# Mixture of experts on TensorE: weights become the streamed operand, and four experts share three passes of 128 rows

## The chip, the cores and the metric

The kernel runs on one core of one Trainium2 chip. The metric is the device time of one execution in microseconds (us). The median of three executions of the kernel before is 2482.52 us (2482.31 to 2486.16).

## What is computed

Two layers of a bidirectional encoder over 1024 tokens of width 1024, all in float32. Each layer has a mixing part (differential attention, latent attention and pooling) and then a mixture of experts: the router picks two of 32 experts for each token, and each expert is a SwiGLU block with a hidden width of 256. The change touches only this last part:

```python
def _hier_moe(h, wg, bg, we, be, w_gate, w_up, w_down):
    ...
    def expert_block(args):
        xb, e = args
        return (jax.nn.silu(xb @ w_gate[e]) * (xb @ w_up[e])) @ w_down[e]
    ...
    y = jnp.zeros((t + 1, d), jnp.float32).at[slot_tok].add(ys.astype(jnp.float32) * slot_w[:, None])
```

`w_gate` and `w_up` are 1024 x 256 for each expert and `w_down` is 256 x 1024, so each of the three is 1 MB in float32. 2048 assignments (1024 tokens, two experts each) are spread over 32 experts, 64 on average.

## The kernel before

Each of the five engines has a program written by hand, and semaphores order them. A layer has three phases with a barrier behind each: phase 1 (normalisation and the first projection), phase 2 (attention, output projection, router logits) and phase 3 (the experts). Phase 3 is the subject here.

An expert has room for 96 tokens (`CAP`). Phase 3 walks over the 32 experts, four to a loop step, and each expert goes through the same stages:

- VectorE compares ranks with slot numbers (`onehot`), TensorE multiplies the result with a small table (`slot_ids`, L896), and VectorE turns that into 96 row numbers for the gather and the scatter. An empty slot gets row 0 for the gather and a number out of bounds for the scatter.
- GpSimd issues an indirect DMA that gathers the 96 rows of `h_dram` (L598).
- TensorE transposes them, eight blocks of 128 columns (`turn_rows`, L904), into the banks PA and PB, from which ScalarE and VectorE copy them to `gT`.
- TensorE computes gate and up (`up_matmuls`, L911). The stationary operand is a 128 x 128 block of the expert's weights and the moving one is `gT[:, k, :]`, 96 columns. There are 2 matrices x 2 halves x 8 blocks of k, so 32 matmuls. The result lies with hidden units on partitions.
- ScalarE applies Silu, VectorE multiplies by up (`hh`).
- TensorE computes down (`down_matmuls`, L918): `hh` is stationary (96 columns), and the weights move, 512 columns at a time, in four matmuls.
- ScalarE and VectorE copy a half each to `Y`, and GpSimd issues the scatter to `y_dram` (L604).

A float32 matmul makes two instructions (weight load and matmul, each twice) and so two matmul rows in the trace. A transpose makes one.

SyncE loads the weights of an expert into one of four slots (a fifth serves the last expert): when `down_full` says that a slot's expert is done, it issues gate, up and down of the expert four further on (L592). Behind phase 3 the outputs are combined with the gates.

Two lines of phase 2 matter too, since they already use a part of TensorE's array. `scores` (L753) multiplies with 64 rows of the array for each of two maps, at rows 0 to 63 and 64 to 127. `values_mla` (L788) multiplies with 64 columns, and two heads write partitions 0 to 63 and 64 to 127 of the same bank in turn:

```python
                for k in range(NT):
                    for h in range(2):
                        m = 2 * pair + h
                        t = pe.matmul(OMT[h * MV:(h + 1) * MV, pair, :], VM[:, k, m * MV:(m + 1) * MV], AT[h][:, k, :],
                                      start=(k == 0), stop=(k == NT - 1))
```

Of the kernel before, what the change touches and what calls it, by code (L numbers as in the profile page):

```python
# [63 lines left out]
NLOG = NG + NE  # L64
OOB = 4096
# [38 lines left out]
class Counts:  # L104
# [22 lines left out]
    def loop(self, eng, key, first, end, by=1):  # L127
# [19 lines left out]
        'ta': 153,  # L147
        'tb': 153,
# [15 lines left out]
        'oh': 34,  # L164
        'g0': 17,
        'g1': 17,
        'w0': 24,
        'w1': 24,
        'w2': 24,
        'w3': 21,  # L170
        'w4': 3,
        'h': 32,
        'ya': 32,
        'yb': 32,
# [4 lines left out]
         'ta': 153,  # L179
         'mine': 153,  # L180
# [8 lines left out]
         'gf': 32,  # L189
         'dn': 32,  # L190
         'yf': 32,
         'small': 1},
 'dve': {'phase': 20,
         'step': 405,
         'tb': 153,
         'mine': 153,
# [16 lines left out]
         'ids': 34,  # L213
         'silu': 32,
         'up': 32,
         'dn': 32,
         'yf': 32,
# [9 lines left out]
          'ids': 34,  # L227
          'ya': 32,
          'yb': 32,
          's0': 16,  # L230
          's1': 16,
          'g0': 17,
          'g1': 17},
# [9 lines left out]
        'dn': 32,  # L243
        'xc': 8,
        'pv': 48,
        'g1': 17,
# [14 lines left out]
        'p3': {'ta': 4,  # L261
               'tb': 4,
               'oh': 4,
               'g0': 2,
               'g1': 2,
               'w0': 3,
               'w1': 3,
               'w2': 3,
               'w3': 3,
               'h': 4,  # L270
               'ya': 4,
               'yb': 4}},
 'act': {'p1': {'ta': 8, 'mine': 8, 'x': 2, 'pf': 10, 'qst': 2},
         'p2': {'ta': 22, 'mine': 22, 'biased': 16, 'max': 8, 'xup': 4},
         'p3': {'ta': 4, 'mine': 4, 'gf': 4, 'dn': 4, 'yf': 4}},
# [21 lines left out]
         'p3': {'step': 4,  # L297
                'tb': 4,
                'mine': 4,
                'ids': 4,  # L300
                'silu': 4,
                'up': 4,
                'dn': 4,
                'yf': 4}},
 'pool': {'p1': {'var': 6},
          'p2': {'var': 2},
          'p3': {'ids': 4,
                 'ya': 4,
                 'yb': 4,
                 's0': 2,  # L310
                 's1': 2,
                 'g0': 2,
                 'g1': 2}},
# [8 lines left out]
        'p3': {'dn': 4}}}  # L322


def program(nc, x, w_in, w_uq, w_ukv, pool_w, w_out, w_router, w_gate, w_up, w_down,
# [8 lines left out]
    with ctx, nc.allow_low_precision(reason="whole numbers below 2**24 become indices"):  # L334
# [31 lines left out]
        class Lay:  # L366
# [56 lines left out]
        gT = L.take(KD, CAP)  # L423
        sg, hh = L.take(2, CAP), L.take(2, CAP)
        Y = L.take(2, D)
        iota = L.take(SEQ + CAP)
        rank = L.take(NE + 2, NT)
# [5 lines left out]
        eids = L.take(4, 2).bitcast(U32)  # L433
        OH = work[:, L.at:L.at + NT * CAP].bitcast(BF16).rearrange("p (r t s) -> p r t s", r=2, t=NT)
        L.at += NT * CAP
        n = (NE + 2) * NT * 3 // 2
        cols = work[:, L.at:L.at + n].bitcast(BF16).rearrange("p (e t c) -> p e t c", e=NE + 2, t=NT)
        L.at += n
# [4 lines left out]
        c_x = [flat(wreg, i * D, (D,)) for i in range(NT)]  # L443
# [13 lines left out]
        GATE, UP = (PS[:, b * HALF:b * HALF + 2 * CAP].rearrange("p (f s) -> p f s", f=2) for b in range(2))  # L457
        DN = PS[0:CAP, SEQ:2 * SEQ]
        IDS = [PS[0:CAP, (4 + r) * HALF:(4 + r) * HALF + 3] for r in range(2)]
# [13 lines left out]
            "onehot_ready", "ids_full", "ids_ready", "gathered0", "gathered1", "gate_full", "up_full", "silu_ready",  # L473
            "h_ready", "down_full", "y_free", "ya_ready", "yb_ready", "scattered0", "scattered1",
            "w0_loaded", "w1_loaded", "w2_loaded", "w3_loaded", "w4_loaded",
            "x_combined", "x2_loaded", "cur_loaded", "held_loaded", "cy_loaded", "cx_half", "cx_ready", "cx_stored",
            "o_w", "o_onehot", "o_ids", "o_conv", "o_g", "o_t", "o_ev", "o_gu", "o_silu", "o_h", "o_dn", "o_y",
            "o_s", "o_free"]
        s = namedtuple("Semaphores", names)(*[sem(name) for name in names])
        wload = [s.w0_loaded, s.w1_loaded, s.w2_loaded, s.w3_loaded, s.w4_loaded]  # L480
# [42 lines left out]
        def overflow_tensor(pe, layer, ready, up_matmuls, down_matmuls):  # L523
            with further_blocks(pe, layer, ready, ((s.o_ids, 1), (s.o_t, 1), (s.o_gu, 1), (s.o_dn, 1))) as (e, c, b):
                pe.wait_ge(s.o_onehot, b + 1)
                for i in range(NT):
                    t = pe.matmul(IDS[0], OH[:, 0, i, :], cols[:, e, i, :], start=(i == 0), stop=(i == NT - 1))
# [9 lines left out]
                up_matmuls(slot[3][:, 0:KD * FF], GATE)  # L537
                up_matmuls(slot[3][:, KD * FF:2 * KD * FF], UP).then_inc(s.o_gu, 1)
                pe.wait_ge(s.o_h, b + 1)
                down_matmuls(slot[3][:, 2 * KD * FF:]).then_inc(s.o_dn, 1)  # L540

        def overflow_scalar(act, layer, ready):
            with further_blocks(act, layer, ready, ((s.o_silu, 1),)) as (e, c, b):
                act.wait_ge(s.o_gu, b + 1)
                act.activation(sg[:, :, :], GATE, ACT.Silu).then_inc(s.o_silu, 1)

        def overflow_vector(dve, layer, ready):
            raised = ((s.o_onehot, 1), (s.o_conv, 2), (s.o_ev, 2), (s.o_h, 1), (s.o_y, 2))
            with further_blocks(dve, layer, ready, raised) as (e, c, b):
                dve.tensor_tensor(OH[:, 0, :, :], iota[:, bass.ds((c + 1) * CAP, CAP)].unsqueeze(1).broadcast_to([P, NT, CAP]),  # L550
# [4 lines left out]
                dve.tensor_reduce(eids[0:CAP, 0, 0:1], IDS[0][:, 0:2], AX.X, ALU.add).then_inc(s.o_conv, 1)  # L555
                dve.wait_ge(s.o_conv, b * 2 + 1)
                dve.scalar_tensor_tensor(eids[0:CAP, 0, 1:2], IDS[0][:, 2:3], float(OOB), eids[0:CAP, 0, 0:1],
                                         ALU.add, ALU.add).then_inc(s.o_conv, 1)
                dve.wait_ge(s.o_t, b + 1)
                dve.tensor_copy(gT[:, 0:4, :], PA[:, 0:4 * CAP].rearrange("p (k s) -> p k s", k=4)).then_inc(s.o_ev, 1)  # L560
                dve.tensor_copy(gT[:, 4:8, :], PB[:, 0:4 * CAP].rearrange("p (k s) -> p k s", k=4)).then_inc(s.o_ev, 1)
                dve.wait_ge(s.o_silu, b + 1)
                dve.tensor_tensor(hh[:, :, :], sg[:, :, :], UP, ALU.mult).then_inc(s.o_h, 1)
                dve.wait_ge(s.o_dn, b + 1)
                for half in range(2):
                    dve.tensor_copy(Y[0:CAP, 0, half * HALF:(half + 1) * HALF],
                                    DN[:, half * HALF:(half + 1) * HALF]).then_inc(s.o_y, 1)

        def overflow_gpsimd(pool, layer, ready):
            with further_blocks(pool, layer, ready, ((s.o_g, 16), (s.o_s, 16), (s.o_free, 1))) as (e, c, b):  # L570
                pool.wait_ge(s.o_conv, b * 2 + 2)
                gather_rows(pool, 0, 0).then_inc(s.o_g, 16)
                pool.wait_ge(s.o_y, b * 2 + 2)
                scatter_rows(pool, 0, 0).then_inc(s.o_s, 16)
# [3 lines left out]
        def overflow_sync(sp, layer, ready):  # L578
            with further_blocks(sp, layer, ready, ((s.o_w, 48),)) as (e, c, b):
                sp.wait_ge(s.o_free, b + 1)  # L580
                steady(sp)
                load_expert(sp, layer, e, 3, s.o_w)
# [4 lines left out]
        def load_expert(sp, layer, e, q, landed):  # L587

            w = slot[q]
            for src, at, k in ((w_gate, 0, KD), (w_up, KD * FF, KD), (w_down, 2 * KD * FF, 2)):  # L590
                n = FF if k == KD else D
                sp.dma_start(w[:, at:at + k * n].rearrange("p (k n) -> p k n", k=k),  # L592
                             src[layer, e].rearrange("(p k) n -> p k n" if k == KD else "(k p) n -> p k n", p=P)
                             ).then_inc(landed, 16)

        def gather_rows(pool, q, r):
            steady(pool)
            return pool.indirect_dma_start(out=G[0:CAP, r, :], out_offset=None, in_=h_dram[:, :],  # L598
                                           in_offset=bass.IndirectOffsetOnAxis(ap=eids[0:CAP, q, 0:1], axis=0),
                                           bounds_check=SEQ - 1, oob_is_err=False)  # L600

        def scatter_rows(pool, q, r):
            steady(pool)
            return pool.indirect_dma_start(out=y_dram[:, :],  # L604
                                           out_offset=bass.IndirectOffsetOnAxis(ap=eids[0:CAP, q, 1:2], axis=0),
                                           in_=Y[0:CAP, r, :], in_offset=None,
# [4 lines left out]
        def _(pe):  # L611
# [12 lines left out]
            wl = [n.on(wload[r], f"w{r}", 16) for r in range(5)]  # L624
            hr, ya, yb = n.on(s.h_ready, "h"), n.on(s.ya_ready, "ya"), n.on(s.yb_ready, "yb")
# [267 lines left out]
            def slot_ids(e, r):  # L893
                pe.wait_ge(s.onehot_ready, oh.next())
                for i in range(NT):
                    t = pe.matmul(IDS[r], OH[:, r, i, :], cols[:, e, i, :], start=(i == 0), stop=(i == NT - 1))  # L896
                t.then_inc(s.ids_full, 1)

            def turn_rows(r):
                pe.wait_ge(gathered[r], gth[r].next())  # L900
                for c, bank, full, k0 in ((ta, PA, s.ta_full, 0), (tb, PB, s.tb_full, 4)):
                    pe.wait_ge(c.sem, c.next())
                    for k in range(4):
                        t = pe.transpose(bank[:, k * CAP:(k + 1) * CAP],  # L904
                                         G[0:CAP, r, k0 + k:D:KD], ident[0:CAP, 0:CAP])
                    t.then_inc(full, 1)

            def up_matmuls(w, bank):
                for f in range(2):
                    for k in range(KD):  # L910
                        t = pe.matmul(bank[:, f, :], w[:, k * FF + f * P:k * FF + (f + 1) * P], gT[:, k, :],  # L911
                                      start=(k == 0), stop=(k == KD - 1))
# [1095 lines left out]
```

## Time and profile before

| | |
|---|---|
| median of three runs | 2482.52 us |
| the profiled execution | 2483.97 us |
| its span in the trace | 2482.1 us |
| TensorE busy | 2202.3 us, 89% of the span |
| phase 3 of layer 1, first to last expert | 825 to 1206 us |
| phase 3 of layer 2, steady part | 2070 to 2420 us and a little on either side |

The profiled execution is 1.5 us above the median, and 1.9 us of it lie outside the span. In the profile PE is the matmul side of TensorE and PEld its weight loads; DVE is VectorE, ACT ScalarE, POOL GpSimd, SP SyncE. The starts of two successive rows of the timeline tell how long a burst of matmuls holds the engine; the duration column of a burst also has the pipeline's latency at its end. Shapes read stationary rows*columns, then the moving operand.

### The profile page before, as it was taken

What the parts mean: (1) busy time and instruction counts of PE and PEld (TensorE: products, weight loads), DVE (VectorE), ACT (ScalarE), POOL (GpSimd) and SP (SyncE); (2) the same over time, 40 slices, a digit from 0 to 9 for tenths busy, and PEclk for the clock granted to TensorE, in tenths of its full rate; (3) what the DMA queues carried; (4) which work ended last, traced back from release to release, by engine and by line L of the source; (5) the groups of instructions that cost most, each with busy time, mean ns of one, the idle gap of its engine ahead of it and who ended that gap; (6) DMA issues with size and microseconds to landing.
All of it is one profiled execution on the core that took longest, in us unless ns stands there. A gap on an engine that the chain in (4) does not pass through costs nothing.

```text
span 2482.1 us, 35487 instructions
## 1 busy us (share of the span) xinstructions
PE 2202.3 (89%) x12472; PEld 1485.6 (60%) x12472; DVE 1103.0 (44%) x2103; ACT 558.9 (23%) x1034; POOL 344.7 (14%) x243
## 2 busy tenths in 40 slices
PE   6999959999998799999488998699999979999991
PEld 3544525666655688888354554356656648888881
DVE  3454447766665322222134453566666652222223
ACT  1111113443433111111011111243433421111110
POOL 1121133000000111111002121500000001111110
PEclk9999969999999899999799999699999989999996
DMA  5101031211113788887521110421111157888875
GB/s 217 43 38 38 34 144 54 99 52 51 60 58 145 277 324 321 312 326 276 191 102 51 76 59 32 146 86 52 60 58 61 49 202 291 325 310 320 323 248 221
DMA packets 91905, 380.42 MB, mean 153 GB/s; under 512 B 12848, under 2 KB 14000, under 8 KB 73392
## 3 DMA queue, kind: packets, MB, share of 16 engines
q1 hardware_dynamic: 72432, 314.49, 34.3%
q0 software_dynamic: 14784, 43.53, 5.3%
q10 hardware_dynamic: 4608, 21.37, 2.1%
q8 instruction: 44, 0.72, 0.1%
q14 instruction: 37, 0.30, 0.0%
HBM read 324.83 MB, written 62.91 MB: 156 GB/s over the span
## 4 chain that ended last, share of the span: by engine, by line
issue 57%; PE 31%; POOL 7%; DMA 2%; DVE 1%; POOLq 1%; SPq 0%; ACT 0%; DVEq 0%; ACTq 0%
PE PS L911 19%; PE PS L918 9%; POOL st L1635 4%; PE PA L904 1%; PE PB L904 1%; POOL wreg L1657 1%; DMA work<-y_dram 1%; POOL wreg L1646 1%; PE PS L896 1%; POOL put L1658 1%; DMA y_dram<-work 0%; POOLq L502 0%; DMA work<-h_dram,work 0%; DVE wreg L1593 0%; DMA q_dram<-work 0%
## 5 line engine op out<-in xcount | busy, mean ns | idle before, releaser
L1635 POOL TENSOR_TENSOR st<-st,cst 128x4 f32<-128x4 f32 (+3 forms) x80 | 149.8, 1872 | 1381.8 <-DVE st L1392 497.0
L1180 DVE COPY work<-PB 128x512 f32<-128x512 f32 (+1 forms) x250 | 161.3, 645 | 269.6 <-PE PB L690 107.4
L911 PEld LDWEIGHTS PS<-work,wreg 128*128 128x128 f32 x2176 | 252.8, 195 | 18.6 <-issue 18.6
L911 PE MATMUL PS<-work,wreg 128*128 128x96 f32 x2176 | 252.4, 278 | 1.8 <-DVE work L1180 1.8
L646 PE MATMUL PS<-wreg 128*128 128x512 f32 (+2 forms) x640 | 241.2, 530 | 2.4 <-ACT wreg L987 2.4
L911 PEld LDWEIGHTS PS<-work,qreg 128*128 128x128 f32 x1920 | 219.1, 192 | 15.2 <-issue 15.2
L827 PE MATMUL PS<-wreg,work 128*128 128x512 f32 x512 | 227.5, 598 | 0.7
L911 PE MATMUL PS<-work,qreg 128*128 128x96 f32 x1920 | 218.4, 275 | 0.0
L1364 DVE CUSTOM_DVE_ANT_0 work<-PS,wreg 128x1024 f32<-128x1024 f32 x128 | 152.5, 1220 | 99.3 <-PE PS L753 97.6
L1055 ACT ACTIVATE work<-work,mn 128x1024 f32<-128x1024 f32 x128 | 146.8, 1147 | 201.5 <-DVE mn L1364 199.7
L1579 DVE TENSOR_TENSOR work<-work,PS 128x192 f32<-128x192 f32 x64 | 22.7, 354 | 367.8 <-PE PS L911 367.8
L646 PEld LDWEIGHTS PS<-wreg 128*128 128x128 f32 x640 | 119.9, 192 | 105.3 <-issue 90.6
L646 PE MATMUL PS<-wreg,work 128*128 128x512 f32 (+2 forms) x480 | 181.4, 531 | 0.0
L827 PEld LDWEIGHTS PS<-wreg,work 128*128 128x128 f32 x512 | 94.8, 190 | 122.1 <-issue 118.7
L775 PEld LDWEIGHTS PS<-qreg,work 128*128 128x128 f32 x1024 | 120.3, 192 | 42.1 <-issue 40.8
L646 PEld LDWEIGHTS PS<-wreg,work 128*128 128x128 f32 x480 | 90.1, 193 | 76.5 <-issue 65.5
L775 PE MATMUL PS<-qreg,work 128*128 128x128 f32 x1024 | 128.4, 278 | 6.5 <-ACT work L1064 6.4
L598 POOL DMA_INDIRECT work<-h_dram,work x68 | 65.8, 968 | 447.7 <-DVE work L1559 447.0
L1584 DVE COPY work<-PS 96x512 f32<-96x512 f32 x64 | 44.0, 688 | 184.2 <-PE PS L918 184.2
L918 PE MATMUL PS<-wreg,work 128*96 128x512 f32 x272 | 122.4, 592 | 0.0
L918 PE MATMUL PS<-qreg,work 128*96 128x512 f32 x240 | 108.0, 592 | 0.0
L1059 ACT ACTIVATE work<-PS,mn 128x1024 f32<-128x1024 f32 x64 | 71.3, 1114 | 162.3 <-DVE mn L1367 162.3
(192 smaller groups left out, 2809.8 us busy)
## 6 DMA issues: line engine op xcount, KB each, us to landing
wreg<-in_w_gate SPq DMA_DIRECT2D x34, 1024.0 KB, 4.9
wreg<-in_w_up SPq DMA_DIRECT2D x34, 1024.0 KB, 7.8
wreg<-in_w_down SPq DMA_DIRECT2D x34, 1024.0 KB, 10.3
qreg<-in_w_gate SPq DMA_DIRECT2D x30, 1024.0 KB, 4.9
qreg<-in_w_up SPq DMA_DIRECT2D x30, 1024.0 KB, 7.8
qreg<-in_w_down SPq DMA_DIRECT2D x30, 1024.0 KB, 10.5
out<-work SPq DMA_DIRECT2D x32, 512.0 KB, 2.6
wreg<-in_alibi SPq DMA_DIRECT2D x16, 1024.0 KB, 5.6
```

Of the source, the lines that this page charges most:

```text
L598: return pool.indirect_dma_start(out=G[0:CAP, r, :], out_offset=None, in_=h_dram[:, :], in_offset=bass.IndirectOffsetOnAxis(ap=eids[0:CAP, ...
L646: t = pe.matmul(PS[:, c * HALF:c * HALF + w], hT1[odd][:, k, :], win[:, k, c0:c0 + w], start=(k == 0), stop=(k == KD - 1))
L775: t = pe.matmul(OD[:, u, :], AT[0][:, k, :], V[:, k, u * DV:(u + 1) * DV], start=(k == 0), stop=(k == NT - 1))
L827: t = pe.matmul(OUT[half], catT[:, k, :], wo[:, k, half * HALF:(half + 1) * HALF], start=(k == 0), stop=(k == 5))
L904: t = pe.transpose(bank[:, k * CAP:(k + 1) * CAP], G[0:CAP, r, k0 + k:D:KD], ident[0:CAP, 0:CAP])
L911: t = pe.matmul(bank[:, f, :], w[:, k * FF + f * P:k * FF + (f + 1) * P], gT[:, k, :], start=(k == 0), stop=(k == KD - 1))
L918: t = pe.matmul(DN[:, half * HALF:(half + 1) * HALF], hh[:, f, :], w[:, f * D + half * HALF:f * D + (half + 1) * HALF], start=(f == 0), st ...
L1055: act.activation(E[:, m % 4, :], SC[:, m % 2, :], ACT.Exp, scale=-1.0, bias=mn[:, m:m + 1], accum_out=rs[:, m:m + 1]).then_inc(s.exp_done, 1)
L1059: act.activation(E[:, m % 4, :], S[m % 2], ACT.Exp, bias=mn[:, m:m + 1], accum_out=rs[:, m:m + 1]).then_inc(s.exp_done, 1)
L1180: t = dve.tensor_copy(dst, src)
L1364: dve.tensor_tensor_reduce(SC[:, m % 2, :], S[m % 2], bias[:, u, :], 1.0, 3.0e38, ALU.add, ALU.min, mn[:, m:m + 1]).then_inc(s.biased, 1)
L1635: pool.tensor_tensor(st[:, 2, c0:c0 + w], st[:, 1, c0:c0 + w], cst[:, K_NH:K_NH + w], ALU.pow).then_inc(s.rstd_ready, 1)
```

## The change

The order of the operands of gate and up is turned round. The tokens (`gT`) are now stationary and the weights move: one matmul takes 256 columns of gate and 256 of up together. Its output has tokens on partitions, so the hidden values have to be transposed again before down (`turn_hidden`, L990, two transposes and a copy of 128 x 256 on VectorE).

Four experts of 96 slots fill three passes of 128 rows. Pass 0 holds expert 0 and 32 slots of expert 1; pass 1 holds 64 slots of expert 1 and 64 of expert 2; pass 2 holds expert 3 and the last 32 slots of expert 2. As two experts share a pass, each matmul covers only a band of columns of the array: 64 and 64 in pass 1, and 64, 32 and 32 in passes 0 and 2. The program names the array's tile for each band: 128 rows by 64 columns at column 0 or 64, and 128 rows by 32 columns at column 64 or 96. Down uses the same bands.

```diff
+PASSES = (((0, 0, CAP, 0), (1, CAP, P, 0)),
+          ((1, 0, 64, P - CAP), (2, 64, P, 0)),
+          ((3, 0, CAP, 0), (2, CAP, P, 64)))
+NPASS = len(PASSES) * NE // GRP
+BANDS = (((0, 64), (64, CAP), (CAP, P)), ((0, 64), (64, P)), ((0, 64), (64, CAP), (CAP, P)))
...
-            def up_matmuls(w, bank):
+            def gate_up(t, g, r, later):
+                evacuated(ta, later)
+                evacuated(tb, later)
+                for x in ((0, 1), (2,), (3,))[t]:
+                    pe.wait_ge(gu_loaded[home(x, g)], gul[home(x, g)].next(2))
+                for k in range(KD):
+                    for b0, b1 in BANDS[t]:
+                        rows = slice(b0, b1)
+                        m = pe.matmul(GU[rows, :].rearrange("p (m n) -> p m n", m=2), gT[r][:, k, rows],
+                                      gate_up_of(home(expert_in(t, b0), g))[:, :, k, :],
+                                      start=(k == 0), stop=(k == KD - 1))
+                m.then_inc(s.gu_full, 1)
...
+                for half in range(2):
+                    ns = slice(half * HALF, (half + 1) * HALF)
+                    for f in range(2):
+                        for b0, b1 in BANDS[t]:
+                            rows = slice(b0, b1)
+                            m = pe.matmul(DN[rows, ns], hT[:, f, rows], down_of(home(expert_in(t, b0), g))[:, f, ns],
+                                          start=(f == 0), stop=(f == 1))
+                m.then_inc(s.down_full, 1)
...
+            def turn_hidden():
+                pe.wait_ge(s.hm_ready, hm.next())
                 for f in range(2):
...
+                    m = pe.transpose(TH[:, f, :], hh[:, f * P:(f + 1) * P], ident)
+                m.then_inc(s.th_full, 1)
...
+                def body(j, first, last):
+                    for p in range(6):
+                        t, g, r = p % 3, p // 3, p % 2
+                        gate_up(t, g, r, int(not (last and p == 5)))
+                        if not (first and p == 0):
+                            down((t + 2) % 3, (p + 5) % 6 // 3)
+                        if not (last and p >= 3):
+                            slot_ids(j * 2 + (g + 1), t, 1 - r)
+                        turn_hidden()
+                        if not (last and p >= 4):
+                            turn_rows(r)
```

Further parts of the diff: `gT` gets a second buffer, the down of a pass runs behind the gate and up of the next one, an empty slot now gets a row number out of bounds for the gather too (so it is not fetched), the weights of gate and up are released and reloaded separately from those of down, and the weights of the next layer's first projection are loaded in another order at the end of phase 3. The passes still gather and scatter one group of rows each, now of up to 128.

On TensorE, one expert stood like this in the steady loop of before (`PS` holds all results, `wreg` and `qreg` the weights, `work` the tokens):

```order
L911 MATMUL PS<-work,wreg 128x96 x32
L894 ISA
L896 ISA
L896 MATMUL PS<-work 96x3
...
L900 ISA
L904 MATMUL PA<-cst,work 128x96 x4
L904 MATMUL PB<-cst,work 128x96 x4
L941 ISA
L918 MATMUL PS<-wreg,work 96x512 x4
```

Thirty-two matmuls of 96 moving columns and four of 512 served one expert. In the changed kernel this is, for the fourth pass, gate and up (L967) and then the down (L983) of the pass before it. Of the eight k of gate and up two are shown, and of the four steps of down one:

```order
L963 REGISTER_ALU
L967 MATMUL PS<-wreg,work 64x512
L967 MATMUL PS<-wreg,work 32x512 x2
L967 MATMUL PS<-wreg,work 64x512
L967 MATMUL PS<-wreg,work 32x512 x2
...
L977 REGISTER_ALU
L983 MATMUL PS<-wreg,work 64x512
L983 MATMUL PS<-wreg,work 32x512
L983 MATMUL PS<-qreg,work 32x512
```

Each step has a matmul of 64 columns and then two of 32, each moving 512 columns, and the next step begins with 64 again. What follows on TensorE behind a pass of two bands is the down of the pass before it (L983, three bands), the numbers, the transposes of the hidden values (L990) and the rows of a later pass:

```order
L967 MATMUL PS<-wreg,work 64x512
L967 MATMUL PS<-qreg,work 64x512
L983 MATMUL PS<-wreg,work 64x512
L983 MATMUL PS<-wreg,work 32x512 x2
...
L943 REGISTER_ALU
L947 MATMUL PS<-work 128x4 x8
L990 MATMUL PS<-cst,work 128x128 x2
L954 REGISTER_ALU
L956 MATMUL PA<-cst,work 128x128 x4
L956 MATMUL PB<-cst,work 128x128 x4
```

Down no longer stands directly behind its own hidden values: it runs one pass later.

## Rows read from the trace of the kernel before

**Rows 1.** The page's head and its 40 slices (tenths busy, granted clock, DMA).
```profile
PE 2202.3 (89%) x12472; PEld 1485.6 (60%) x12472; DVE 1103.0 (44%) x2103; ACT 558.9 (23%) x1034; POOL 344.7 (14%) x243
...
PE   6999959999998799999488998699999979999991
...
PEclk9999969999999899999799999699999989999996
DMA  5101031211113788887521110421111157888875
```

**Rows 2.** Busy time of stretches of phase 3: engines, granted clock, DMA share, GB/s.
```profile
842.00:1195.00 353.00, 353.00 (x2626) 289.90 (x2625) 79.52 (x179) 50.62 (x97) 56.36 (x60) 1.00 0.85 311
2070.00:2420.00 350.00, 350.00 (x2600) 286.99 (x2599) 78.98 (x178) 49.74 (x95) 56.02 (x59) 1.00 0.84 307
900.00:1000.00 100.00, 100.00 (x755) 83.17 (x754) 21.82 (x49) 14.01 (x27) 16.14 (x17) 1.00 0.88 321
```

**Rows 3.** All waits of PE from 820 to 1207 us (total, times, longest).
```profile
PE PA L904 <- DMA work<-h_dram,work: 5.2, 1, 5.2
PE PS L911 <- DVE work L1180: 0.9, 1, 0.9
```

**Rows 4.** Timeline of PE, one expert: start us, us, what.
```profile
945.89 7.28 PE L911 MATMUL PS<-work,qreg 128*128 128x96 f32 x64
953.01 0.48 PE L896 MATMUL PS<-work 128*96 x8
953.35 0.65 PE L904 MATMUL PA<-cst,work 96*128 96x96 f32 x4
...
954.28 3.60 PE L918 MATMUL PS<-qreg,work 128*96 128x512 f32 x8
957.72 7.28 PE L911 MATMUL PS<-work,qreg 128*128 128x96 f32 x64
```

**Rows 5.** Timeline of PE in phase 2, bursts that use half the array.
```profile
458.56 1.99 PE L753 MATMUL PS<-qreg,work 64*128 64x512 f32 x8
460.48 0.66 PE L809 MATMUL PA<-cst,work 128*128 128x128 f32 x4
461.07 1.97 PE L788 MATMUL PS<-work,qreg 128*64 128x128 f32 x32
462.97 0.71 PE L817 MATMUL PA<-put,pwd 128*128 x4
```

**Rows 6.** Timeline of PE in phase 2, whole-array bursts around a half-array one.
```profile
426.36 0.60 PE L766 MATMUL PB<-cst,work 128*128 128x128 f32 x4
426.79 0.60 PE L766 MATMUL PA<-cst,work 128*128 128x128 f32 x4
427.32 1.99 PE L753 MATMUL PS<-qreg,wreg 64*128 64x512 f32 x8
429.25 2.05 PE L775 MATMUL PS<-qreg,work 128*128 128x128 f32 x16
431.13 0.60 PE L766 MATMUL PB<-cst,work 128*128 128x128 f32 x4
...
434.95 1.95 PE L775 MATMUL PS<-qreg,work 128*128 128x128 f32 x16
436.74 0.60 PE L766 MATMUL PB<-cst,work 128*128 128x128 f32 x4
```

**Rows 7.** DMA: a queue's packets, MB, share; issues with KB and us to landing.
```profile
q0 software_dynamic: 14784, 43.53, 5.3%
...
qreg<-in_w_down SPq DMA_DIRECT2D x30, 1024.0 KB, 10.5
...
work<-h_dram,work POOLq DMA_INDIRECT x68, 4.3
```

More of the change, by code:

```diff
@@ L163 @@
         'mask': 1,
[L164 to L174, printed above, removed]
+        'oh': 24,
+        'g0': 12,
+        'g1': 12,
+        'gu0': 16,
+        'gu1': 16,
+        'gu2': 16,
+        'gu3': 8,
+        'gu4': 8,
+        'dn0': 8,
+        'dn1': 8,
+        'dn2': 8,
+        'dn3': 4,
+        'dn4': 4,
+        'hm': 24,
+        'thk': 24,
+        'idr': 24,
+        'ya': 24,
+        'yb': 24,
         'wrs': 1,
@@ L891, in rank_tokens, with slot_ids @@
                 t.then_inc(s.rank_full, 1)
-            def slot_ids(e, r):
+            def slot_ids(group, t, r, first=False):
                 pe.wait_ge(s.onehot_ready, oh.next())
+                if not first:
+                    pe.wait_ge(s.ids_ready, idr.next())
                 for i in range(NT):
-                    t = pe.matmul(IDS[r], OH[:, r, i, :], cols[:, e, i, :], start=(i == 0), stop=(i == NT - 1))
-                t.then_inc(s.ids_full, 1)
+                    m = pe.matmul(IDS, OH[:, r, i, :], cols[:, i, bass.ds(group * (2 * GRP) + 2 * t, 4)],
+                                  start=(i == 0), stop=(i == NT - 1))
+                m.then_inc(s.ids_full, 1)
             def turn_rows(r):
@@ new lines, in down @@
+            def down(t, g):
+                pe.wait_ge(s.th_kept, thk.next())
+                pe.wait_ge(s.ya_ready, ya.next())
+                pe.wait_ge(s.yb_ready, yb.next())
+                for x in ((0, 1), (2,), (3,))[t]:
+                    pe.wait_ge(dn_loaded[home(x, g)], dnl[home(x, g)].next())
+                for half in range(2):
+                    ns = slice(half * HALF, (half + 1) * HALF)
+                    for f in range(2):
+                        for b0, b1 in BANDS[t]:
[3 more added lines that the diff above has]
+                m.then_inc(s.down_full, 1)
@@ L950, in _ @@
+                body(0, True, False)
+                with n.loop(pe, "p3", 1, NPASS // 6 - 1) as j:
+                    body(j, False, False)
+                body(NPASS // 6 - 1, False, True)
+                down(2, 1)
+                idr.next()
             pe.wait_ge(s.consts_loaded, 22)
@@ L1629, in _ @@
             sct = [n.on(scattered[r], f"s{r}", 16) for r in range(2)]
-            gth = [n.on(gathered[r], f"g{r}", 16) for r in range(2)]
             def rsqrt(c0, w):
@@ L1867, in phase3 @@
+                load_rows(4, 5)
             def phase3(layer):
                 sp.dma_start(iota, slots_iota).then_inc(s.iota_loaded, 16)
-                load_expert(sp, layer, 1, 1, wload[1])
-                sp.wait_ge(gathered[1], gth.next())
-                steady(sp)
-                gth.next(NE // 2)
-                load_expert(sp, layer, NE - 1, 4, wload[4])
-                def body(j, last):
-                    for q in range(3 if last else 4):
-                        sp.wait_ge(s.down_full, dn.next())
-                        steady(sp)
-                        load_expert(sp, layer, j * 4 + q, q, wload[q])
@@ L1881, in phase3, with gu_next, dn_next @@
-                with n.loop(sp, "p3", 1, NE // 4 - 1) as j:
-                    body(j, False)
-                body(NE // 4 - 1, True)
+                load_expert(sp, layer, 1, 1, gu_loaded[1], dn_loaded[1])
+                used(gathered[1], gth.next())
+                gth.next(NPASS // 2 - 1)
+                load_expert(sp, layer, 3, 4, gu_loaded[4], dn_loaded[4])
+                def gu_next(e, q):
+                    load_gate_up(sp, layer, e, q, gu_loaded[q])
+                def dn_next(e, q):
+                    load_down(sp, layer, e, q, dn_loaded[q])
@@ new lines, in group @@
+                def group(e, g, first, no_fourth):
+                    used(s.gu_full, guf.next())
+                    gu_next(e + 4, 0)
+                    if not first:
+                        used(s.down_full, dn.next())
+                        dn_next(e + 2, 2)
+                        dn_next(e + 7, 3 + g)
+                    used(s.gu_full, guf.next())
+                    gu_next(e + 5, 1)
+                    used(s.down_full, dn.next())
+                    dn_next(e + 4, 0)
+                    used(s.gu_full, guf.next())
+                    gu_next(e + 6, 2)
+                    if not no_fourth:
+                        gu_next(e + 11, 4 - g)
+                    used(s.down_full, dn.next())
+                    dn_next(e + 5, 1)
@@ new lines, in phase3 @@
+                group(0, 0, True, False)
+                group(GRP, 1, False, False)
+                with n.loop(sp, "p3", 1, NE // (2 * GRP) - 1) as j:
+                    group(j * (2 * GRP), 0, False, False)
+                    group(j * (2 * GRP) + GRP, 1, False, False)
+                group(NE - 2 * GRP, 0, False, True)
+                used(s.down_full, dn.next())
+                dn_next(NE - 2, 2)
+                dn_used = dn.last(), dn.next(), dn.next()
+                gu_used = guf.next(), guf.next(), guf.next()
```

483 lines of the change are left out of this document (263 added, 220 removed).

## The prediction

> **What bounds the kernel now.** I read the page's slices first. TensorE is busy 89% of the span, and in slices 14 to 19 and 34 to 39, which are phase 3, the DMA engines stand at 7 to 8 tenths too [rows 1]. So there are two candidates there. The stretches settle it: from 842 to 1195 us and from 2070 to 2420 us PE is busy for every microsecond at full clock, while DMA has a share of 0.85 and VectorE, ScalarE and GpSimd are busy for 14 to 23% of the time [rows 2]. The waits of PE confirm it: in the whole phase it waits 6.1 us in two pieces, both at the start [rows 3]. Phase 3 is bound by what TensorE is given to do, and DMA is close behind. The rest of the kernel (phases 1 and 2) is not touched.
>
> One expert takes 957.72 - 945.89 = 11.83 us [rows 4]: gate and up 7.12 us for 64 instructions (0.111 each), the numbers 0.34, eight transposes 0.93, down 3.44 for eight instructions (0.43 each). Four experts, the unit of the change, take 47.3 us, and there are eight such groups in each of two layers, 16 in all. An instruction of 96 moving columns costs 0.111 us and one of 512 costs 0.43: per column the second is cheaper (0.84 ns against 1.16), because in the first the load of a 128-column stationary block (PEld 83 of 100 us busy) [rows 2] is not covered by the stream. Turning the operands round attacks that.
>
> **The change, part by part.** What I count is instructions that stream 512 columns, and how many of them run at the same time.
>
> *Removed per group of four:* 4 x 64 instructions of gate and up and 4 x 8 of down, 42.2 us, with transposes and numbers 47.3.
>
> *Added:* gate and up have 8 k times 3, 2 and 3 bands, 64 matmuls or 128 instructions; down has 4 steps times the same bands, 32 matmuls or 64 instructions. At 0.43 us one after another that is 192 x 0.43 = 82 us, far more than now. So everything hangs on bands running side by side.
>
> *Do bands overlap?* Where both bands are 64 columns wide, yes. L788 runs 32 instructions of 128 moving columns in 462.97 - 461.07 = 1.90 us [rows 5], where whole-array ones of the same length take 436.74 - 434.95 = 1.79 for 16 [rows 6]. L753, with 512 columns and half the rows, takes 1.92 us for eight [rows 5], where one after another would be 3.44. In both the program has two instructions for one half and then two for the other, so the halves run side by side in spite of that order. A pass of two bands therefore costs two slots of 0.43 us per step: (8 + 4) x 2 x 0.43 = 10.3 us.
>
> *And 64 beside 32?* No row has that. The nearest is what happens when the shape of the tile changes. Four transposes take 0.43 us up to the next four (426.36 to 426.79), but 0.53 before the half-array L753 (426.79 to 427.32): 0.10 us in which nothing is streamed. L753's four pairs should take 1.72 and take 1.93 (427.32 to 429.25): 0.21 for the exposed weight load at entry and the stop at exit. The L775 behind it takes 1.88 us instead of 1.79 [rows 6]. A change of shape thus stops the stream for about 0.10 us, and the new shape's first weights are loaded in the open: about 0.10 for 128 columns, and 0.06 for 64 (L788: 1.90 less 16 x 0.109 is 0.16, of which 0.10 is the stop). From that an estimate of 0.03 for 32. The engine loads weights ahead everywhere except here, which says it finishes one shape before it begins another. I take a step from 64 to 32 columns to be such a change. The bounds are 0 (widths mix freely, the rival below) and 0.20 us (the price with 128-column weights).
>
> A step of a pass with three bands is then: two instructions of 64 columns alone (0.86), a change, two pairs of 32 side by side (0.86), a change back; 1.72 + 0.10 + 0.03 + 0.10 + 0.06 = 2.0 us. There are 2 passes x (8 + 4) = 24 such steps: 48.0 us.
>
> The Trainium skill speaks to this step (TensorEngine Tiling (Array Packing), Key Properties, with the list under Available Configurations): it counts 128x64 and 128x32 as different configurations and says that "Changing tiling mode (not just tile) drains the TensorE". This case's trace agrees for whole against half array (0.10 us), and has no row for 64 against 32. By that rule the sum is the one here; by the same page's sentence that tiles work independently, taken alone, it would be the rival's.
>
> *The whole-array work of a pass:* numbers 0.34, rows 0.93 [rows 4], two new transposes 2 x 0.11, and a change of shape into and out of this block (0.33): 1.8 us, 5.5 for three passes. Against before one set of numbers and rows less. The new stage Silu, product, transpose, copy, down is covered: down of the pass before stands between gate and up and `turn_hidden` and takes at least 3.4 us, and ScalarE and VectorE are nearly idle (14 and 22 of 100 us) [rows 2]. Without that cover it would cost some 1.5 us a pass. The copy of `hT` is hidden by rows and the next gate and up.
>
> *Transfers:* the same 12.6 MB of weights per group, now over a longer time, so hidden; gathers fetch only the 2048 used rows of a layer instead of 96 for each expert. Hidden too.
>
> *Sum:* 48.0 + 10.3 + 5.5 = 63.8 us per group against 47.3, +16.5, times 16 = +264 us. The first passes of a layer need one more set of numbers, compares and rows before the first gate and up, and the last pass has its hidden values transposed with little cover: about 2 us a layer, +4. The order of the next layer's loads moves nothing that I can price above 2 us either way. 2484.0 + 268 = 2752 us for a profiled run; it stands 1.5 us above the median, so **2750 us**.
>
> **The rivals.**
>
> *Widths mix freely (faster).* If the 64-column band and the two of 32 run side by side, a step of three bands costs two slots like one of two, and a group has 36 steps x 0.86 = 30.9 + 5.5 = 36.4 us on TensorE. DMA then decides: it is busy 0.88 of 47.3 = 41.6 us per group [rows 2], and the dropped padding is part of that (q0 carries 43.53 MB, of which 2 layers x 2048 rows x 4 KB are scattered and 26.7 MB gathered; 16.8 will be) [rows 7]. That leaves 40 to 41.6 us; with 41 the gain is 6.3 x 16 = 100 us: 2388 less 1.5, so 2386, range 2360 to 2420. For it: halves overlap perfectly, and no row contains the two widths together. Against it: the stop at each change of shape. The point at which it decides is a step of three bands of (47.3 - 10.3 - 5.5) / 24 = 1.31 us, three slots. Below it the change pays. Chance 0.15.
>
> *Widths exclude each other, but without a stop.* The same four slots and no price of a change: 24 x 0.28 = 6.7 us less per group, 107 in all: about 2643. For it only that 64 and 32 columns are closer relatives than 128 and 64. Chance 0.09.
>
> *Only neighbours overlap.* If a band can join only the instruction just ahead of it, three bands take three slots: 24 x 1.29 + 15.8 = 46.8 us, 2475 to 2488. Against it: L753's halves start four instructions apart and still overlap fully. Chance 0.03.
>
> *Something waits or the clock falls.* A smaller part of the array works in the passes of three bands. The granted clock is 1.00 in phase 3 now, and the slices fall below 9 only where PE is idle [rows 1, 2]. If it fell to the lower level, 1.2 GHz instead of 2.4, for the work of a twentieth of phase 3's new 1020 us, that would add 51 us (2800), and for a tenth 102 (2850). Chance 0.05.
>
> **How the numbers follow.** The forecast, a stop at each change between 64 and 32 columns, has 0.68. Its own range goes from 0.20 us per step for the two changes (2720) to 0.40 (2800). With the rival without a stop (0.09) the range begins at 2635, and with the milder part of the last rival (0.03) it ends at 2830: together 0.80. Faster by over 0.2% (about what a measurement of this kernel can tell from no change): 0.15 and half of the neighbours' case, 0.17. Within 0.2%: 0.02. Slower: 0.81.
>
> **What would show it.** In the timeline of PE, gate and up of a pass of three bands should take 8 x 2.0 = 16.0 us from its first row to the next burst, and one of two bands 6.9 us; down 8.0 and 3.4. A group should take 64 us from pass 0 to pass 0. DMA share in phase 3 should fall to about 0.6 and PE stay busy without waits; phase 3 should be some 134 us longer in each layer, and phases 1 and 2 unchanged. q0 should carry 33.6 MB. I am wrong if a step of three bands takes about 0.86 us: then PE will wait for weights, and DMA share will be near 1. I am also wrong in part if a step is 1.7, or if `turn_hidden` waits for `hm_ready`.

## The result and the profile after

| | before | after |
|---|---|---|
| median of four runs | 2482.41 us | 2714.24 us |
| lowest to highest | 2480.45 to 2486.16 | 2713.78 to 2717.92 |
| ratio, 95% interval | | 1.0935 [1.0916, 1.0954] |

The changed kernel is 9.3% slower: 231.8 us. The forecast was 2750 us in a range of 2635 to 2830. The profiled execution took 2714.12 us with a span of 2712.3.

The head and the slices of the page after, and queue 0, answer to [rows 1, 7]:

```profile
PE 2442.1 (90%) x10728; PEld 1104.8 (41%) x10728; DVE 1111.1 (41%) x2181; ACT 526.0 (19%) x970; POOL 321.5 (12%) x207
...
PE   7999769999978999999599996899999699999992
...
PEclk9999879999998999999899997899999799999996
DMA  5111212111145666565521113131111556666645
...
q0 software_dynamic: 13824, 33.58, 3.3%
```

PE is busy 240 us longer with 1744 fewer instructions, its weight loads have fallen by 381 us, and in phase 3 DMA stands at 5 or 6 tenths where it stood at 7 or 8. Queue 0 carries 10 MB less: the padding is gone.

A stretch of phase 3 after (columns as in [rows 2]), and all waits of PE over 815 to 1340 us (as in [rows 3]):

```profile
900.00:1200.00 300.00, 300.00 (x1195) 74.95 (x1194) 57.98 (x150) 22.97 (x44) 32.43 (x30) 1.00 0.63 235
```

```profile
PE PA L956 <- DMA work<-h_dram,work: 4.9, 1, 4.9
PE PS L947 <- DVE work L1633: 2.3, 1, 2.3
PE PS L947 <- DVE work L1645: 1.6, 1, 1.6
PE PS L983 <- DVE work L1680: 0.8, 1, 0.8
PE PS L990 <- DVE work L1674: 0.7, 1, 0.7
```

PE never pauses between 900 and 1200 us, the clock is 1.00, and the five waits of the whole phase are 10.3 us. So nothing new is waited for; PE has more to do. The timeline of PE over one group of three passes shows what, in place of [rows 4]:

```profile
1006.73 0.35 PE L947 MATMUL PS<-work 128*128 x8
1006.94 0.42 PE L990 MATMUL PS<-cst,work 128*128 128x128 f32 x2
1007.19 0.61 PE L956 MATMUL PA<-cst,work 128*128 128x128 f32 x4
1007.64 0.61 PE L956 MATMUL PB<-cst,work 128*128 128x128 f32 x4
1008.18 15.95 PE L967 MATMUL PS<-wreg,work 128*64 128x512 f32 x48
1024.06 1.62 PE L983 MATMUL PS<-wreg,work 128*64 128x512 f32 x3
1025.07 0.62 PE L983 MATMUL PS<-qreg,work 128*32 128x512 f32 x1
1025.52 0.59 PE L983 MATMUL PS<-wreg,work 128*32 128x512 f32 x1
1025.52 0.59 PE L983 MATMUL PS<-qreg,work 128*32 128x512 f32 x1
1026.05 1.62 PE L983 MATMUL PS<-wreg,work 128*64 128x512 f32 x3
...
1032.00 0.35 PE L947 MATMUL PS<-work 128*128 x8
...
1033.45 0.64 PE L967 MATMUL PS<-wreg,work 128*64 128x512 f32 x1
...
1040.37 7.96 PE L983 MATMUL PS<-wreg,work 128*64 128x512 f32 x24
1048.26 0.35 PE L947 MATMUL PS<-work 128*128 x8
...
1049.71 15.95 PE L967 MATMUL PS<-qreg,work 128*64 128x512 f32 x48
1065.59 0.64 PE L983 MATMUL PS<-wreg,work 128*64 128x512 f32 x1
...
1069.18 0.35 PE L947 MATMUL PS<-work 128*128 x8
```

Read the starts. Gate and up of three bands lasts 1024.06 - 1008.18 = 15.88 us for eight steps, 1.985 a step; of two bands 1040.37 - 1033.45 = 6.92, 0.865 a step. The downs take 7.94 and 7.89 with three bands and 3.59 with two. The whole-array block is 1008.18 - 1006.73 = 1.45 us. The group is 1069.18 - 1006.73 = 62.45 us, where before it was 47.3.

The rows from 1024.06 to 1026.05 are one step of down with three bands: two instructions of 64 columns, then two pairs of 32 (x3 takes in the first of these, since neighbours that read the same buffer share a row). The second pair starts at 1025.52 in both bands, so the two bands of 32 run side by side. They do not run beside the 64 columns: the first of them in `qreg` starts 1.01 us behind the 64-column pair, which needs 0.86 alone. The next 64 columns start 0.53 us behind the last pair, where instructions of one width follow each other every 0.43.

### The profile page after: what moved, and what is told of

Same layout as the page of the kernel before. It is cut to its first block, busy times and chain, and to the rows that moved or that the text cites. A ratio compares the mean times of both kernels' runs of the same rounds, so it can differ in the third digit from the quotient of the medians.

```text
span 2712.3 us, 31238 instructions
## 1 busy us (share of the span) xinstructions
PE 2442.1 (90%) x10728; PEld 1104.8 (41%) x10728; DVE 1111.1 (41%) x2181; ACT 526.0 (19%) x970; POOL 321.5 (12%) x207
## 3 DMA queue, kind: packets, MB, share of 16 engines
q0 software_dynamic: 13824, 33.58, 3.3%
## 4 chain that ended last, share of the span: by engine, by line
issue 52%; PE 37%; POOL 6%; DMA 2%; DVE 1%; POOLq 1%; PEldq 0%; ACT 0%; SPq 0%; DVEq 0%; ACTq 0%
PE PS L967 23%; PE PS L983 11%; POOL st L1736 4%; DMA work<-y_dram 1%; POOL wreg L1758 1%; PE PA L956 1%; POOL wreg L1747 1%; PE PB L956 1%; POOL put L1759 1%; PE PS L990 0%; PE PS L947 0%; DMA work<-h_dram,work 0%; POOLq L532 0%; DMA y_dram<-work 0%; DMA q_dram<-work 0%
## 5 line engine op out<-in xcount | busy, mean ns | idle before, releaser
L967 PE MATMUL PS<-wreg,work 128*32 128x512 f32 (+1 forms) x1280 | 497.2, 608 | 0.0
L967 PE MATMUL PS<-qreg,work 128*64 128x512 f32 (+1 forms) x768 | 307.8, 604 | 0.0
L983 PE MATMUL PS<-wreg,work 128*64 128x512 f32 (+1 forms) x640 | 249.7, 606 | 0.0
L967 PEld LDWEIGHTS PS<-wreg,work 128*32 128x32 f32 (+1 forms) x1280 | 97.8, 122 | 366.8 <-issue 362.2
L1674 DVE TENSOR_TENSOR work<-work,PS 128x256 f32<-128x256 f32 x48 | 20.2, 421 | 549.6 <-ACT work L1194 549.6
L983 PE MATMUL PS<-qreg,work 128*64 128x512 f32 (+1 forms) x384 | 155.9, 605 | 1.5 <-DVE work L1680 1.5
L651 POOL DMA_INDIRECT y_dram<-work x48 | 48.2, 1005 | 858.4 <-DVE work L1653 489.3
L1653 DVE COPY work<-PS 128x512 f32<-128x512 f32 x48 | 33.2, 692 | 270.9 <-PE PS L983 270.9
L1194 ACT ACTIVATE work<-PS 128x256 f32<-128x256 f32 x48 | 18.4, 384 | 613.5 <-PE PS L967 613.5
L983 PEld LDWEIGHTS PS<-wreg,work 128*64 128x64 f32 (+1 forms) x640 | 49.5, 121 | 195.0 <-issue 195.0
```

Source lines behind the costliest of these rows:

```text
L651: return pool.indirect_dma_start(out=y_dram[:, :], out_offset=bass.IndirectOffsetOnAxis(ap=eids[0:n, q, 1:2], axis=0), in_=Y[0:n, r, :], i ...
L967: m = pe.matmul(GU[rows, :].rearrange("p (m n) -> p m n", m=2), gT[r][:, k, rows], gate_up_of(home(expert_in(t, b0), g))[:, :, k, :], star ...
L983: m = pe.matmul(DN[rows, ns], hT[:, f, rows], down_of(home(expert_in(t, b0), g))[:, f, ns], start=(f == 0), stop=(f == 1))
L1653: dve.tensor_copy(Y[:, r, HALF:D], DN[:, HALF:D]).then_inc(s.yb_ready, 1)
```

## The experiments

Times are medians; a ratio stands against the kernel before, measured again beside each set, with its 95% interval. Unless something else is said, an experiment is built on the changed kernel.

**Four quarters instead of a half and two quarters** (`e1_quarters`). The same work in equal widths:

```diff
-BANDS = (((0, 64), (64, CAP), (CAP, P)), ((0, 64), (64, P)), ((0, 64), (64, CAP), (CAP, P)))
+BANDS = (((0, 32), (32, 64), (64, CAP), (CAP, P)), ((0, 64), (64, P)), ((0, 32), (32, 64), (64, CAP), (CAP, P)))
```

> The 64-column band of the two mixed passes is split into two of 32, so each of these passes has four equal bands; the pass of two 64-column bands stays. Theory (a change between 64 and 32 columns stops the stream and serialises the widths): the changes inside a pass are gone and four bands run side by side, so a step falls from 1.98 us to 0.86, TensorE's group from 62.5 us to about 36, and DMA (busy 0.62 of 62.5 = 39 us per group now) becomes the bound at 39 to 41: 2714 - 16 x 22.5 = 2355 us, between 2340 and 2400. Rival (at most two bands run at once, whatever their width): a step of four bands costs four slots, 1.72 us, 2640 us or more. Rival (bands of 32 are slow in themselves): slower than 2714.

Measured: 2305.86 us, ratio 0.9286 [0.9271, 0.9302]. With a third more instructions in these passes the kernel is 408 us faster than the changed one and 7.1% faster than before. Its timeline of PE, one pass and the next block, and its stretch from 900 to 1050 us:

```profile
973.14 7.07 PE L967 MATMUL PS<-wreg,work 128*32 128x512 f32 x64
980.03 3.62 PE L983 MATMUL PS<-qreg,work 128*32 128x512 f32 x32
983.59 0.35 PE L947 MATMUL PS<-work 128*128 x8
```

```profile
900.00:1050.00 150.00, 147.55 (x1204) 53.62 (x1198) 48.79 (x123) 18.68 (x36) 28.24 (x26) 1.00 1.00 396
```

Sixty-four instructions of 32 columns take 980.03 - 973.14 = 6.89 us: four run side by side, each step 0.86 us. The 1.12 us between this and 1.985 is the price of mixing two widths. The time is 49 us below what I expected: I had taken DMA to be full at 40 to 41.6 us a group, and it was not. At a share of 0.88 it had moved 321 GB/s [rows 2]; at 1.00 it moves 396, more than 321 / 0.88 = 365.

**The two widths in separate loops** (`e3_widths_apart`). All eight steps of the 64-column band, then all eight of the two of 32, and the same for down:

```diff
+APART = ((((0, 64),), ((64, CAP), (CAP, P))), (((0, 64), (64, P)),), (((0, 64),), ((64, CAP), (CAP, P))))
...
-                for k in range(KD):
-                    for b0, b1 in BANDS[t]:
+                for bands in APART[t]:
+                    for k in range(KD):
+                        for b0, b1 in bands:
```

> Same instructions as the changed kernel, in another order: in a pass of three bands the 64-column band goes through all its steps first, then the two of 32 through theirs. Theory with two parts (four slots a step because the widths exclude each other, plus 0.13 us for each change): the slots stay, 22 of 24 changes of a pass go, some 2.8 us for each of two passes of a group, 16 groups: 90 us less, 2624 (2605 to 2645). Rival (the widths exclude each other and the changes cost nothing): 2714. Rival (each change hides a whole slot, so order alone brings overlap): below 2500.

**The order of the bands turned in every other step** (`e4_turned_every_other`). Each second step begins with the width that the step before ended with, so that half of the changes are gone:

```diff
-                    for b0, b1 in BANDS[t]:
+                    for b0, b1 in (BANDS[t][::-1] if k % 2 else BANDS[t]):
...
-                        for b0, b1 in BANDS[t]:
+                        for b0, b1 in (BANDS[t][::-1] if f else BANDS[t]):
```

> Same instructions as the changed kernel; every other step goes through its bands backwards, so a step of three bands has one change of width instead of two. Theory (0.13 us a change): 24 steps x 0.13 us x 16 groups = 50 us less, 2664 (2650 to 2680), half way to the kernel with the widths apart. Rival (the cost hangs on something else than the number of changes, such as the first band waiting for the last): 2714.

Measured: 2626.57 us, ratio 1.0579 [1.0561, 1.0596], and 2668.5 us, ratio 1.0752 [1.0734, 1.077]. Gate and up of a three-band pass in the timeline of the first, then of the second:

```profile
1028.50 14.07 PE L969 MATMUL PS<-qreg,work 128*64 128x512 f32 x48
```

```profile
1000.81 15.02 PE L967 MATMUL PS<-wreg,work 128*64 128x512 f32 x48
```

That is 15.95 us with all 15 changes, 15.02 with eight and 14.07 with one, 0.13 to 0.14 us for each. A group falls by 5.37 us with the widths apart, for 40 changes fewer, and by 2.94 with the order turned, for 22 fewer: 20 inside gate and up and inside down, and two more because gate and up of a pass of three bands now ends with 64 columns, with which the down behind it begins. Both make 0.134 us a change. How much of it is a stop and how much a weight load in the open, no run splits.

Without the changes four slots of 0.43 us remain per step. Separate loops need these four even if 64 and 32 columns could overlap, since they never put the two widths beside each other but once; that the widths do not overlap is shown where they are neighbours. With the order turned, gate and up lasts 14.86 us from start to start; eight changes taken off, 13.8 are left, 1.72 or four slots a step. Of the 1.12 us that a step of mixed widths costs more than one of equal widths, about 0.27 are the two changes and 0.85 the two slots that could not be shared.

**The whole array in every pass** (`e5_whole`), to see what tiling itself costs. This kernel leaves out the second expert's weights: all 128 rows of a pass are multiplied with the first expert's. The transfers are the same.

```diff
-BANDS = (((0, 64), (64, CAP), (CAP, P)), ((0, 64), (64, P)), ((0, 64), (64, CAP), (CAP, P)))
+BANDS = (((0, P),),) * 3
```

> Each pass is one band of 128 columns; this leaves out the second expert's weights in a pass (all 128 rows are multiplied with the first one's), all transfers stay. It is the bound of packing without any tiles. Theory: 36 steps x 0.86 us + 5 us = 36 us per group on TensorE, DMA decides at 39 to 41 us: 2355, the same as with four equal bands, so tiling in itself costs nothing. Rival (tiles carry a price of their own): the kernel with four equal bands is slower than this one by over 1%.

Measured: 2294.52 us, ratio 0.9243 [0.9228, 0.9259], 0.5% below the quarters. Gate and up, and the down behind it, in its timeline:

```profile
955.18 7.03 PE L967 MATMUL PS<-qreg,work 128*128 128x512 f32 x16
962.05 3.60 PE L983 MATMUL PS<-wreg,work 128*128 128x512 f32 x8
```

Sixteen whole-array instructions take 962.05 - 955.18 = 6.87 us, 64 quarter ones 6.89. So equal tiles cost nothing that these rows show. This kernel too lies below what I expected from a full DMA (2355 us), which puts the 49 us of the first experiment down to that limit and not to the quarters.

**Quarters in all three passes** (`e2_all_quarters`), and on top of it **the gather ahead of the scatter on GpSimd** (`e6_gather_first`):

```diff
+BANDS = (((0, 32), (32, 64), (64, CAP), (CAP, P)),) * 3
...
+                        if not (last and p >= 3):
+                            gather((p + 3) % 6, 1 - r)
...
-                        if not (last and p >= 3):
-                            gather((p + 3) % 6, 1 - r)
```

> Four bands of 32 columns in every pass, so no change between 64 and 32 is left anywhere in phase 3; only the changes into and out of the whole-array block stay. Against the kernel with quarters in the mixed passes (2306) this takes away two changes of width per group (0.13 us each) on TensorE, 4 us at most, and nothing if DMA, which is busy 1.00 at 398 GB/s there, decides: 2300 to 2306. Rival (a 32-column band in a uniform pass costs more than a 64-column one): above 2312.

> As with four bands in every pass, and GpSimd issues the gather of a pass ahead of the scatter of the pass before, about 1.3 us earlier. TensorE's only waits in the steady part of the quarters kernel are for gathers (0.5 to 1.1 us in one pass of each three). Theory A (DMA is full, the period of 36.9 us is the transfers'): the waits only move to the weights, no change, 2300 to 2306. Theory B (the waits come from the late issue of the gather): about 0.9 us x 16 groups = 14 us less, 2290.

Measured: 2303.71 us, ratio 0.9268 [0.9248, 0.9288], and 2293.8 us, ratio 0.9237 [0.9222, 0.9253]. The first can't be told from the kernel with quarters in two passes (2305.86), so in the pass of two bands quarters bring nothing that shows. The waits of PE from 840 to 1110 us in the first:

```profile
PE PA L956 <- DMA work<-h_dram,work: 6.5, 7, 1.8
```

and in the second, with its stretch from 900 to 1100 us:

```profile
PE PS L967 <- DMA wreg<-in_w_up: 1.4, 2, 0.7
PE PS L983 <- DVE work L1680: 0.8, 1, 0.8
```

```profile
900.00:1100.00 200.00, 198.56 (x1894) 73.14 (x1890) 59.24 (x153) 25.91 (x50) 32.33 (x32) 1.00 0.99 397
```

With passes this short the gathered rows came last. The timelines show why: DVE writes the row numbers, POOL issues. First the kernel without the exchange, then the one with it:

```profile
962.33 0.15 DVE L1645 TENSOR_SCALAR work<-work 128x1 uint32<-128x1 uint32 x1
...
962.76 1.01 POOL L651 DMA_INDIRECT y_dram<-work  x1 [11.02 <-DVE work L1653]
964.07 1.22 POOL L645 DMA_INDIRECT work<-h_dram,work  x1 [0.30 <-issue]
```

```profile
965.79 0.15 DVE L1645 TENSOR_SCALAR work<-work 128x1 uint32<-128x1 uint32 x1
...
966.84 1.02 POOL L645 DMA_INDIRECT work<-h_dram,work  x1 [9.56 <-DVE work L1645]
968.16 1.01 POOL L651 DMA_INDIRECT y_dram<-work  x1 [0.31 <-issue]
```

The gather stood behind a scatter whose issue takes GpSimd 1.3 us. Its numbers (L1645) were written at 962.48, before the scatter began, and it was issued 1.6 us later; put ahead, it is issued 0.9 us behind its numbers. PE's waits for gathered rows are gone, and most passes take 11.89 us, as between these two rows of its PE (three take 35.7):

```profile
964.49 0.35 PE L947 MATMUL PS<-work 128*128 x8
...
976.38 0.35 PE L947 MATMUL PS<-work 128*128 x8
```

The medians are 0.4% apart and the intervals of the ratios overlap a little, though the slowest execution of the second kernel (2296.0) is faster than the fastest of the first (2299.1); the waits say what the gain is made of. PE and DMA are now full together, at 397 GB/s. It is the best version: 7.6% faster than before.

**The operands turned round, without packing** (`e7_swap_only`), built on the kernel before:

```diff
-                        up_matmuls(w[:, 0:KD * FF], GATE).then_inc(s.gate_full, 1)
-                        up_matmuls(w[:, KD * FF:2 * KD * FF], UP).then_inc(s.up_full, 1)
...
+                        for k in range(KD):
+                            t = pe.matmul(GU.rearrange("p (m n) -> p m n", m=2), gT[:, k, :], gu[:, :, k, :],
+                                          start=(k == 0), stop=(k == KD - 1))
...
+                        pe.wait_ge(s.hm_ready, hm.next())
+                        for f in range(2):
+                            t = pe.transpose(TH[:, f, :], hhm[0:CAP, f * P:(f + 1) * P], ident[0:CAP, 0:CAP])
```

> The kernel before with one part of the change alone: tokens stationary and weights moving, one expert of 96 rows at a time on the whole array, no packing and no bands; the hidden values are transposed directly ahead of down. Theory (the exchange in itself is neutral and the loss of the changed kernel is all in its bands): gate and up 6.86 us instead of 7.12, two transposes 0.22, and TensorE waits about 0.7 us for the copy of the transposed values, so 12.5 us an expert instead of 11.8: 2483 + 64 x 0.65 = 2525, between 2490 and 2545. Rival (the exchange itself is the loss): 2600 or more.

Measured: 2538.46 us, ratio 1.0215 [1.0198, 1.0232]. One expert in its timeline:

```profile
954.96 7.03 PE L945 MATMUL PS<-qreg,work 128*96 128x512 f32 x16
961.83 0.48 PE L902 MATMUL PS<-work 128*96 x8
962.17 0.64 PE L910 MATMUL PA<-cst,work 96*128 96x96 f32 x4
...
963.10 0.33 PE L952 MATMUL PS<-cst,work 96*128 96x96 f32 x2
964.17 3.67 PE L924 MATMUL PS<-qreg,work 128*96 128x512 f32 x8 [0.75 <-DVE work L1596]
967.68 4.88 PE L945 MATMUL PS<-qreg,work 128*96 128x512 f32 x11
```

An expert takes 967.68 - 954.96 = 12.72 us instead of 11.83. Gate and up gain 0.25 us (6.87 for 7.12); the new transposes and the wait for their copy cost 1.07, and down takes 0.07 more. Times 64 experts, 0.89 is 57 us, and the medians are 55 apart (the kernel before took 2483.65 beside it). Turning round alone loses; it earns its place only because it lets four experts share three passes (3 x 11.89 = 35.7 us against 4 x 12.72 = 50.9).

**The next layer's weights loaded late** (`e8_late_loads`), for a difference at the end of layer 1 (below). It ran once:

```diff
-                load_rows(6, 7)
...
-                load_rows(0)
...
-                load_rows(3)
...
-                load_rows(1, 2)
+                used(s.gu_full, gu_used[2])
+                load_rows(6, 7, 0, 3, 1, 2)
```

> The changed kernel, with six of the eight row blocks of the next layer's first weights issued only behind the last gate and up, and not from 43 us ahead of the end. It tests the 12 us by which the stretches between and behind the layers got shorter. Theory (the last scatter of layer 1 landed in 3.3 us instead of 8.2 because the loads no longer stand beside it): the last scatter takes about 8 us again and the next layer's first transposes start about 5 us later after the last matmul (35 us instead of 30): 2719. Rival (the gain is in the barrier and the branches behind it): no change, 2714.

Measured: 2718.53 us in one run, which lies 0.6 us above the highest run of the changed kernel: the total alone decides nothing. The chain at the end of layer 1 does, in before, after and this kernel:

```profile
1207.88 8.18 DMA y_dram<-work
...
1216.36 5.46 POOLq L502
```

```profile
1328.52 3.26 DMA y_dram<-work
...
1331.96 4.00 POOLq L532
```

```profile
1325.24 9.31 DMA y_dram<-work
...
1334.74 4.00 POOLq L532
```

The last scatter lands in 3.26 us when the loads of the next layer have gone out over the last passes, and in 8.18 and 9.31 when they go out with it. From the start of the last matmul of layer 1 to the next transposes it is 38.3, 30.1 and 36.0 us.

## Why the prediction was right, and where its numbers missed

*A step of three bands, 2.0 us.* It held: 1.985 in gate and up and 7.94 / 4 = 1.985 in down. The cause was split into two, and the runs show both. Two widths exclude each other: with equal widths the step is 0.86 us (first experiment), and with the order turned four slots stay behind the price of the changes. And each change costs 0.134 us, where the working had (0.28 / 2) = 0.14. That the total came so near is in part luck. The working split it into 0.10 for the stop and 0.06 and 0.03 for the loads; the 0.06 came out of 16 x 0.109, but [rows 6] has 1.79 / 16 = 0.112, which leaves 0.01 for that load, and the 0.03 was an estimate from the 0.06. The Trainium skill (TensorEngine Tiling (Array Packing), Key Properties) says that changing the tiling mode drains the engine; this case's runs agree now for 64 against 32 columns too, with 0.134 us a change and no slot shared. Why two widths that stand next to each other share no slot stays open.

*A step of two bands, 0.86 us.* It held: 0.865, and the halves run side by side though the program has them in turn. Together with its down, which stands behind a burst that ends with 32 columns, the pass takes 6.92 + 3.59 = 10.5 us, 0.2 more than the sum had.

*The whole-array work of a pass, 1.8 us.* This is the term that was mis-sized: it measures 1.45. The numbers take 0.21 instead of 0.34, and the 0.33 for the changes into and out of the block barely shows in it: the eight transposes take 0.99 with it, where they took 0.93 [rows 4]. Three passes make 1.1 us a group, steps of 1.985 instead of 2.0 make another 0.4, and the 0.2 above goes the other way. The group is 62.45 instead of 63.8, and 16 x 1.35 is 22 us of the 38 by which the sum was too high.

*Transfers, and the new stage, hidden.* Both held: PE did not wait for weights, and waited 10.3 us in all in phase 3 against 8.1 (6.1 in [rows 3], which begin at 820 us, and 2.0 just ahead of that), and `turn_hidden` (L990) waited once, 0.7 us. DMA share was forecast at 0.6 and is 0.63. Queue 0 carries 33.58 MB, as worked out.

*The ends, +4 us and otherwise nothing above 2.* This step failed. Phase 3 grew by 120.4 and 121.4 us, together 16 groups of 15.1 and nothing beside; the 4 us for first and last passes did not come. Outside phase 3 about 12 us were won: 8.2 between the layers, 2.6 behind the second, 1.1 in phases 1 and 2 of layer 2. The prediction had put the new order of the next layer's loads at nothing above 2 us, without a row for it. What the order moves is the moment at which their bytes go out, and the last scatter was queued among them. The late loads, in one run, give back 5.9 of the 8.2 us. The rest, with the shorter POOLq L532 (4.00 for 5.46) beside it, was not tried apart. 22 + 4 + 12 = 38 us: the sum closes.

*The rivals.* Widths mixing freely, a step of three slots and a fall of the clock all are not what the trace shows: the step is four slots, the clock 1.00. That a change costs no stop is refuted by the turned order; the kernel with nearly all changes taken away took 2627 us, near the 2643 of that rival. The number of the free mixing rival deserves a word, since equal widths make its case real. Its TensorE time was right (36.4 us a group forecast, 35.7 measured with quarters and the gather first); its bound by DMA (2386) was 82 to 92 us above the two kernels with quarters in all passes. I had multiplied the busy share by time and read a full DMA off it. But a share of 0.99 carries 397 GB/s where 0.88 carried 321, and a group passes in 35.7 us. By an estimate it moves 14.6 MB (321 GB/s over 47.3 us is 15.2, less 0.6 of padding, a sixteenth of the 10 MB that queue 0 lost), which makes 408 GB/s; the same view has 403 from 900 to 1000 us. The Trainium skill (HBM Reference, Specifications (TRN2)) puts a core's share at about 358 GB/s and adds that a core that streams alone measures well above it; these traces agree, with 396 to 403.

## What to carry to other kernels

Give the column tiles of a pass one width, even if this takes more instructions: the same packing lost 9% with widths of 64 and 32 mixed and won 7% with four of 32 in their place. If widths must be mixed, group them; here that took the price of the changes away and no more, and the kernel stayed 5.8% slower than before. A share of busy DMA is no linear gauge of what it can still carry, and on a queue that issues both, a gather for which TensorE will wait belongs ahead of a scatter for which it will not.

## What the runs showed of the hardware

Four tiles of 32 columns, each streaming 512 columns, run at the full rate: 64 instructions in 6.89 us, as 16 of the whole array in 6.87. A change between tiles of 64 and of 32 columns costs 0.134 us, and the two widths share no slot. One core moved 396 to 403 GB/s of weights, gathered and scattered rows at a share of 0.99 to 1.01. Weight loads, which took 83 of 100 us before [rows 2], take 73 of 200 in the best version, though TensorE has about as many instructions there (12264 against 12472).
